# One region border instead of two, TensorE matmuls behind three norms, merged gate rows, and a reordered input stage with its low halves on VectorE

**Trace summary.** The page is one execution under the profiler, slowest core; times in us unless marked ns, Lnnn a source line. Parts: engine busy times, 40 slices in busy tenths (PEclk is TensorE's granted clock), DMA queues, the critical chain, the costliest instruction groups (busy, mean ns, idle before and its releaser), DMA issues. The chain is left out here.

```text
span 2663.0 us, 30985 instructions
## 1 busy us (share of the span) xinstructions
PE 2510.7 (94%) x12166; PEld 1990.8 (75%) x12166; DVE 1434.6 (54%) x2076; ACT 1022.9 (38%) x1529; POOL 386.7 (15%) x342
## 2 busy tenths in 40 slices
PE   8989899998999999999988889999999988999997
PEld 5667786776788888777878768877767756787775
DVE  5576354544466643673334556677342374776733
ACT  5772435344432222453234543222243374322223
POOL 4544310010100000000054320000110132000001
PEclk9999899999999999999988999999999998999999
DMA  6323205330233233222210012222322201222231
GB/s 192 128 80 126 74 1 193 119 103 24 79 103 100 95 88 97 87 94 73 87 29 13 32 56 87 87 93 86 111 95 95 95 1 56 71 88 94 85 114 54
DMA packets 98175, 225.66 MB, mean 85 GB/s; under 512 B 28265, under 2 KB 44921, under 8 KB 96971
## 3 DMA queue, kind: packets, MB, share of 16 engines
q1 hardware_dynamic: 84920, 206.65, 24.1%
q10 hardware_dynamic: 13112, 17.04, 2.0%
HBM read 215.46 MB, written 13.43 MB: 86 GB/s over the span
## 5 line engine op out<-in xcount | busy, mean ns | idle before, releaser
L235 DVE TENSOR_TENSOR w_low<-w_raw,w_high 128x1024 fp32r<-128x1024 f32 (+2 forms) x337 | 402.5, 1196 | 785.8 <-ACT w_high L225 785.3
L297 PE MATMUL bank<-x_high,w_high 128*128 128x512 f32 x1840 | 746.6, 406 | 32.6 <-DVE x_low L511 19.5
L298 PE MATMUL bank<-x_low,w_high 128*128 128x512 f32 x1840 | 733.6, 399 | 0.0
L299 PE MATMUL bank<-x_high,w_low 128*128 128x512 f32 x1840 | 730.4, 397 | 0.0
L225 ACT ACTIVATE w_high<-w_raw 128x1024 fp32r<-128x1024 f32 (+2 forms) x380 | 385.9, 1019 | 584.2 <-PE bank L299 465.1
L297 PEld LDWEIGHTS bank<-x_high,w_high 128*128 128x128 f32 x1840 | 349.4, 190 | 139.0 <-issue 50.2
L298 PEld LDWEIGHTS bank<-x_low,w_high 128*128 128x128 f32 x1840 | 349.6, 190 | 86.9 <-issue 5.5
L299 PEld LDWEIGHTS bank<-x_high,w_low 128*128 128x128 f32 x1840 | 349.1, 190 | 85.8
L297 PE MATMUL bank<-f_high,w_high 128*128 128x512 f32 x528 | 209.5, 397 | 0.8 <-DVE w_low L235 0.8
L298 PE MATMUL bank<-f_low,w_high 128*128 128x512 f32 x528 | 209.1, 396 | 0.0
L299 PE MATMUL bank<-f_high,w_low 128*128 128x512 f32 x528 | 208.3, 395 | 0.0
(11 more groups left out here) (627 smaller groups left out, 3606.9 us busy)
## 6 DMA issues: line engine op xcount, KB each, us to landing
w_raw<-in_ffn_in_dram SPq DMA_DIRECT2D x132, 512.0 KB, 3.2
w_raw<-in_ffn_out_dram SPq DMA_DIRECT2D x48, 512.0 KB, 3.5
w_raw<-in_gdn_in_dram SPq DMA_DIRECT2D x24, 512.0 KB, 3.2
w_raw<-in_mix_in_dram SPq DMA_DIRECT2D x22, 512.0 KB, 3.7
w_raw<-in_ffn_out_dram SPq DMA_DIRECT2D x24, 384.0 KB, 3.1
w_raw<-in_swa_qk_dram SPq DMA_DIRECT2D x12, 512.0 KB, 3.2
bias_rows<-bias_row ACTq DMA_DIRECT2D x4, 1280.0 KB, 14.1
w_raw<-in_mix_gate_a_dram SPq DMA_DIRECT2D x8, 512.0 KB, 3.2
```

What stands on the lines that cost most here:

```text
L235: (on or self.nc.vector).tensor_tensor(self.low[c % SPLIT][:, 0:w], self.raw[c % RAW][:, 0:w], self.high[c % SPLIT][:, 0:w].bitcast(F32), ...
L297: nc.tensor.matmul(out, wh, high[:, k, :], start=first + at == 0, stop=False)
L298: nc.tensor.matmul(out, wh, low[:, k, :], start=False, stop=False)
L299: last = nc.tensor.matmul(out, wl, high[:, k, :], start=False, stop=first + at == depth - 1)
```

**Starting point.**

| what | value |
|---|---|
| time, median of 3 runs | 2656.96 us (2652.69 to 2657.08) |
| profiled execution: its own time, its span | 2665.16 us, 2663.0 us |
| TensorE matmul busy (PE) | 2510.7 us, 94% |
| VectorE / ScalarE / GpSimd busy | 1434.6 / 1022.9 / 386.7 us |
| granted TensorE clock, mean | 0.971 |
| a low half on VectorE (L235) | 337 times, mean 1196 ns |
| a low half on GpSimd (L235) | 43 times, mean 2508 ns |

**Reference program.**

```python
# first block: one input projection, gates, and the merge of two recurrent branches
h = rms_norm(x, norm_mix_g[l])
proj = h @ w_in[l] + b_in[l]
y_a = rwkv7_branch(proj[..., :cb0], ...) @ w_branch_a[l]
y_b = rglru_branch(proj[..., cb0:cb1], proj[..., cb1:cb2], ...) @ w_branch_b[l]
merged = (sigmoid(proj[..., cb2:cg1]) * y_a + sigmoid(proj[..., cg1:]) * y_b)
x = x + merged @ w_mix_out[l]
x = x + cross_attention(rms_norm(x, norm_x_g[l]), rms_norm(mem, norm_mem_g[l]), w_cq[l], w_ckv[l], w_co[l])
x = x + conv_ffn(rms_norm(x, norm_ffn_g[l]), ...)
# second block: two layers; the even mixer has 2 x 6 gate columns b_a and a_a
q_a, k_a, v_a, z_a, b_a, a_a, q_b, k_b, v_b = split(x @ w_in, EVEN_SPLITS)
beta = sigmoid(b_a)
g = -exp(a_log) * softplus(a_a + dt_bias)
...
h = layer_norm(ALPHA * h + mix, ln_g[layer, 0], ln_b[layer, 0])
ffn = conv_ffn_2(h, ...)
h = layer_norm(ALPHA * h + ffn, ln_g[layer, 1], ln_b[layer, 1])
```

**Change tried.**

- Region ends: semaphores get fixed numbers, alternately from two ranges; GpSimd clears a region's range after its block, and no second meeting follows.
- Layer norms: six matmuls on constants are put behind the statistics of three of the four layer norms; their result is not used.
- Gate rows: the two sums of 6 rows (24 matmuls each) become one of 12 rows; the second six rows are then moved by a DMA.
- Input stage: all low halves on VectorE, at the end of each block's work; small products, the edge inverse and its transfers one or two blocks later; the waits for stores of the gates and of the inverse leave the region.
- Merge region: the memory's halves come ahead of the first weight chunks, in other raw buffers.

```diff
+@contextmanager
+def own_semaphores(nc, names):
+    STAGES[0] += 1
+    SEMAPHORES[0] += 1
+    numbers = range(LOWEST, LOWEST + len(names)) if SEMAPHORES[0] % 2 else range(PAST - len(names), PAST)
+    sems = [nc.alloc_semaphore(f"{name}_{STAGES[0]}", num=n) for name, n in zip(names, numbers)]
+    yield sems
+    nc.gpsimd.sem_clear(numbers)
+    for sem in sems:
+        nc.release_semaphore(sem)
...
-    with nc.Block(no_gpsimd_drain=True) as block:
-        yield block, dict(zip(names, sems, strict=True))
-    nc.clear_and_free_semaphores(sems)
-    nc.all_engine_barrier(sem_only=True)
+    with own_semaphores(nc, names) as sems:
+        with nc.Block(no_gpsimd_drain=True) as block:
+            yield block, dict(zip(names, sems, strict=True))
...
+    def pe_awake(self, out, C, count):
+        for _ in range(count):
+            self.nc.tensor.matmul(out, C["over_d"][:], C["restart"][:], start=True, stop=True)
...
+            norm_a.pe_stats(pe, C, 0)
+            norm_a.pe_awake(norm_a.centre, C, 6)
...
+            norm_b.pe_stats(pe, C, 0)
             if odd:
+                norm_b.pe_awake(norm_b.centre, C, 6)
...
+            sp.wait_ge(R["solved"], 1)
+            sp.dma_start(keep["solved_flat"].rearrange("b m s t -> (b m) (s t)"), SOL[:]).then_inc(
+                keep["solved_out"], 16)
...
-                if i in (5, 7, 9, 11):
+                if i in (6, 8, 10, 12):
...
-                if i in (22, 24):
-                    part = (i - 22) // 2
+                if i in (24, 25):
+                    part = i - 24
...
-            W.split_high(act, 1 + SPLIT)
+            W.split_high(act, 3 + SPLIT)
...
+            W.split_low(dve, 3 + SPLIT)
             dve.wait_ge(R["rstd_ok"], 2)
...
-                if 27 <= i < 32:
-                    solve(1 + 6 * (i - 27), 7 + 6 * (i - 27))
+                if 28 <= i < 34:
+                    solve(1 + 5 * (i - 28), 6 + 5 * (i - 28))
...
+                W.split_low(dve, min(W.ahead(name, n), W.end("mix_gate_b") + SPLIT - 1))
...
-                W.split_low(pool, W.ahead(name, n), nc.gpsimd)
...
+            sp.wait_ge(R["mem_low"], 4)
+            sp.wait_ge(R["mem_sq"], 1)
+            W.load(sp, c0 + SPLIT + 1)
...
+            W.split_high(act, c0 + SPLIT)
             for i, half in enumerate(keep["mem"]):
...
-            for i in range(2):
-                o6 = slice(i * GDN_HEADS, (i + 1) * GDN_HEADS)
-                for k in range(ND):
-                    out = PS[6 + i][0:GDN_HEADS, :]
+            for k in range(ND):
+                out = PS[6][0:2 * GDN_HEADS, :]
+                nc.tensor.matmul(out, C["ba_high"][:, k, :], high[:, k, :], start=k == 0, stop=False)
+                nc.tensor.matmul(out, C["ba_high"][:, k, :], low[:, k, :], start=False, stop=False)
+                gates = nc.tensor.matmul(out, C["ba_low"][:, k, :], high[:, k, :], start=False, stop=k == ND - 1)
...
+            act.dma_start(z[:], gate_rows[GDN_HEADS:2 * GDN_HEADS, :]).then_inc(R["z_moved"], 16)
```

More of the change, by code:

```diff
@@ L96 @@
 STAGES = [0]
+SEMAPHORES, LOWEST, PAST = [0], 124, 256
+@contextmanager
[8 more added lines that the diff above has]
+        nc.release_semaphore(sem)
 @contextmanager
 def stage(nc, *names):
-    STAGES[0] += 1
-    sems = [nc.alloc_semaphore(f"{name}_{STAGES[0]}") for name in names]
-    with nc.Block(no_gpsimd_drain=True) as block:
-        yield (block, *sems)
-    nc.clear_and_free_semaphores(sems)
-    nc.all_engine_barrier(sem_only=True)
+    with own_semaphores(nc, names) as sems:
+        with nc.Block(no_gpsimd_drain=True) as block:
+            yield (block, *sems)
 @contextmanager
@@ L453, in pe_centre, with pe_stats @@
             self.S["centre_ok"], 1)
-    def pe_stats(self, pe, C):
+    def pe_awake(self, out, C, count):
+        for _ in range(count):
+            self.nc.tensor.matmul(out, C["over_d"][:], C["restart"][:], start=True, stop=True)
+    def pe_stats(self, pe, C, before):
+        self.spare_free(pe)
+        self.pe_awake(self.e2, C, before)
         pe.wait_ge(self.S["sum_ok"], ND - 6)
         self.nc.tensor.matmul(self.e1, C["over_d"][:], self.sum[:], start=True, stop=False)
-        self.spare_free(pe)
         pe.wait_ge(self.S["squares_ok"], ND - 2)
@@ L782, in mixer_region @@
                 "spans", "crossed", "at", "bt", "kt", "rt", "keys", "keys_copied", "keys_out", "keys_in", "product", "step",
-                "solved", "solved_out", "mask_in", "covered", "score", "rows", "row_out", "tables", *(f"out{b}" for b in range(4)),
+                "solved", "mask_in", "covered", "score", "rows", "row_out", "tables",
                 "lam_act", "lam_dve", *FOLD) as (block, R):
@@ L802, in _ @@
             W.load(sp, W.end("mix_gate_b") + SPLIT)
-            for b in range(4):
-                sp.wait_ge(R[f"out{b}"], 16 * 2 * ND // 4)
+            sp.wait_ge(R["solved"], 1)
+            sp.dma_start(keep["solved_flat"].rearrange("b m s t -> (b m) (s t)"), SOL[:]).then_inc(
+                keep["solved_out"], 16)
         landed = 16 * (len(early) + len(constants))
@@ L822, in _ @@
                 W.sums(pe, PS, name, [(n, 0)], high, low)
-                if i in (5, 7, 9, 11):
-                    k = (i - 5) // 2
+                if i in (6, 8, 10, 12):
+                    k = (i - 6) // 2
                     pe.wait_ge(R["conved"], k + 1)
@@ L922, in ahead_of @@
                     nc.scalar.activation(falling[:, j, :], falling[:, j, :], ACT.Exp, scale=rate).then_inc(R["falls"], 1)
-                if i == 24:
+                if i == 27:
                     act.wait_ge(R["rest"], NA)
                     act.dma_start(level_mask[:], A["level_mask"]).then_inc(R["mask_in"], 16)
-                if i == 25:
+                if i == 26:
                     act.wait_ge(R["keys"], 2)
@@ L936, in ahead_of @@
                             R["keys_out"], 16)
-                if i == 26:
+                if i == 27:
                     act.wait_ge(R["keys_out"], 16 * B)
                     act.dma_start(SOL[:], keep["keys_flat"].rearrange("b m s t -> (b m) (s t)")).then_inc(R["keys_in"], 16)
[L940 to L948, removed]
             for i, (name, n) in enumerate(blocks):
                 ahead_of(i)
-                W.split_high(act, W.ahead(name, n))
+                W.split_high(act, min(W.ahead(name, n), W.end("mix_gate_b") + SPLIT - 1))
                 W.evacuated(act, name, n)
@@ L974, in _ @@
                     m = ND * of + n
+                    if m == 3:
+                        act.wait_ge(R["rest"], NA)
                     if m >= 4:
-                        act.wait_ge(R[f"out{m % 4}"], 16 * (m // 4))
+                        act.wait_ge(keep["gates_out"][m % 4], 16 * (m // 4))
                     nc.scalar.activation(gate[m % 4][:], p[:], ACT.Sigmoid, bias=C["b_gates"][:, m:m + 1]).then_inc(
@@ L979, in _ @@
                     act.wait_ge(R["raw_read"], i + 1)
-                    act.dma_start(gates[of][:, n, :], gate[m % 4][:]).then_inc(R[f"out{m % 4}"], 16)
+                    act.dma_start(gates[of][:, n, :], gate[m % 4][:]).then_inc(keep["gates_out"][m % 4], 16)
                 if i == 0:
@@ L1185, in _ @@
                     crossing()
-                if i == 27:
+                if i == 28:
                     dve.wait_ge(R["keys_in"], 16)
-                if 27 <= i < 32:
-                    solve(1 + 6 * (i - 27), 7 + 6 * (i - 27))
-                if i == 31:
+                if 28 <= i < 34:
+                    solve(1 + 5 * (i - 28), 6 + 5 * (i - 28))
+                if i == 33:
                     dve.wait_ge(R["step"], EDGE - 2)
                     nc.vector.memset(SOL[:, 0:EDGE * EDGE:EDGE + 1], 1.0).then_inc(R["solved"], 1)
+                W.split_low(dve, min(W.ahead(name, n), W.end("mix_gate_b") + SPLIT - 1))
             dve.wait_ge(R["crossed"], 1)
@@ L1198, in _ @@
                 fold.pool(pool, k)
-            pool.wait_ge(W.low_done, 3)
             def gate_input(k):
@@ L1298, in _ @@
         def _(sp):
-            W.load(sp, c0 + SPLIT + 1)
             sp.dma_start(g_lora[:], A["g_lora"]).then_inc(R["g_in"], 16)
             sp.dma_start(SA[:], gates[0]).then_inc(R["a_in"], 16)
+            sp.wait_ge(R["mem_low"], 4)
+            sp.wait_ge(R["mem_sq"], 1)
+            W.load(sp, c0 + SPLIT + 1)
             sp.wait_ge(R["mem_low"], ND)
@@ L1413, in _ @@
         def _(act):
-            W.split_high(act, c0 + SPLIT)
             act.wait_ge(keep["mem_in"], 32)
@@ L1517, in _ @@
             steps = Steps(dve, R["own"])
-            W.split_low(dve, c0 + SPLIT)
             for j in range(NA):
@@ L1527, in _ @@
                         R["mem_low"], 1)
+            W.split_low(dve, c0 + SPLIT)
             def scaled(j):
@@ L1939, in _ @@
         def _(sp):
+            sp.wait_ge(keep["solved_out"], 16)
+            for b in range(P // EDGE):
```

(47 more changed lines are left out.)

**Predicted.** The prediction took TensorE, busy 94% of the span, as the bound. Its terms, 12 + 2 + 5.8 + 4.5 + 4.5, made some 29 us and a likeliest time of 2628 us, range 2612 to 2646.

**After the run.** Change in run time: -1.7%.

The changed kernel takes 2610.5 us (2609.21 to 2615.0, four runs) against 2657.0 us: the ratio is 0.9826, 95% interval 0.9805 to 0.9848, so it is faster by 46.5 us. The forecast was 2628 us with a range from 2612 to 2646, so the direction was right and the gain lies past the end of the range. The profiled execution took 2615.0 us itself, 4.5 us above the median; its span is 2613.1 us. The profiled execution of the kernel before lay 8.2 us above its own median, so a difference between the two traces is that of one pair of executions.

The account below looks back on a forecast made before the run.

Parts of the forecast that it names:

- 12 of waits: Input stage: about 12 of 19 us of TensorE's waits for GpSimd's low halves and the keys' operands come back.
- 2 of clock: Input stage: some 2 us more from the clock, which stood at 0.84 behind such a wait.
- the moved stores: Moving the stores was expected to give about 0.
- The second meeting: Region borders: an estimated 0.5 us saved at each of nine borders, 4.5 us.
- The rival, VectorE as the new bound: Input stage: 30-odd low halves add about 40 us to VectorE, TensorE's waits grow, about 2664 us; chance of slower 0.04.
- The norms' term: Layer norms: six new matmuls keep TensorE busy, so matmuls behind three waits run faster, 1.5 us each, 4.5 us.
- the gate rows: Gate rows: 24 matmuls fall away on TensorE at 0.24 us each, 5.8 us.
- The merge region's new order: Merge stage: its changed order was expected to give about 0.

**Why the prediction fell short.**

**The main cause.** The kernel became 46.5 us faster above all because the input stage lost its waits and, with them, its stretches at the lower clock: with the low halves back on GpSimd and the old order back (small products and edge inverse at their old blocks, five chunks split ahead, the region waiting for its gate stores), the changed kernel took 2640.0 us, about 28 of the 46.5 us came back, and the stage took 282.5 instead of 251.8 us. The forecast put this stage at 14 us, 12 of waits and 2 of clock. That term was mis-sized by half or more, and it is the step that failed: between the traces before and after, the stage lost 25.1 us of idle time and 9.6 us of slower matmuls. The rest of the miss is some 8 to 10 us that no run assigns; against them stand the 4.5 us that the forecast gave the norms and that did not come, so two errors partly cancelled.

**What was missed in the stage: the clock.** The forecast gave the clock some 2 us, from one stretch at 0.84. But the same 1222 matmuls of the stage kept TensorE busy for 253.5 us before and 243.9 us after, 9.6 us less. Stretches at 0.91, 0.89 and 0.87 all went to 1.00. A granted clock of 0.83 in 20 us is a mixture of the two levels, 1.2 and 2.4 GHz: behind a wait the matmuls start 0.43 us apart, then 0.23 us. Each wait of 4.4 to 5.1 us that the kernels with one part undone have in this stage came with such a stretch at 0.83. With only five instead of seven weight chunks split ahead, one wait of 4.4 us came back, and the stage became 7.6 us longer: 4.3 us of idle and 3.3 us of slower matmuls. With the low halves alone back on GpSimd it was a wait of 5.1 us, with 4.8 us of idle and 1.8 us of slower matmuls. So waits cost their length and between 0.4 and 0.8 of it again. The forecast took two thirds of the waits' length and little of the second part.

**What was missed: waits that stood under other names in the list of TensorE's waits.** The stage's idle time was 33.0 us, not the 19 us of its two large waits, and it fell to 7.9 us, of which 5.3 us are the first load. The two large waits went almost whole, 18.8 us where 12 were forecast. The wait for the branch gates (2.9 us) went, and the one at the border behind the stage fell from 5.3 to 2.4 us. The forecast put the moved stores at nothing; with the old input stage and its waits for the gate stores put back that border took 4.1 us, so they are worth up to 1.7 us there. The second meeting, put back alone, made it 3.0 us.

**Low halves or order?** Both, and neither alone. In stage time, putting the low halves back on GpSimd cost 6.6 us, the old order alone 14.0 us, both together 30.7 us. The key products show how two causes share one wait: it was 9.4 us before, 5.1 us with the halves on GpSimd in the new order, 4.4 us with the halves on VectorE in the old order, and 0.2 us with neither old part. A third wait, near 265 us in the kernel before, needed both old parts. Before, in order of time:

```profile
263.38 0.09 DVE L1192 MEMSET edge_inverse<- 128x32 f32 x1
...
263.50 0.33 ACTq L942 DMA_DIRECT2D first_solved_flat<-edge_inverse  x1
263.92 1.06 ACT L225 ACTIVATE w_high<-w_raw 128x1024 fp32r<-128x1024 f32 x1 [3.28 <-DVE edge_inverse L1192]
...
265.06 2.35 POOL L235 TENSOR_TENSOR w_low<-w_raw,w_high 128x1024 fp32r<-128x1024 f32 x1 [5.96 <-ACT w_high L225]
...
267.55 0.77 PE L297 MATMUL bank<-x_high,w_high 128*128 128x512 f32 x1 [5.17 <-POOL w_low L235]
```

ScalarE stood until the edge inverse was finished, because the store of it was next in its own queue; so the high half came late, GpSimd took 2.35 us for the low half, and TensorE sat for 5.17 us. Either the halves on VectorE or the new order was enough to remove this wait: neither kernel with one part undone has it.

**The rival, VectorE as the new bound, was wrong for a reason that the rows can show.** The forecast saw VectorE as the engine that could become the bound, and counted some 40 us of additional low halves against it (the 39 that moved make 47 us at its 1196 ns). Its busy time in the stage stayed where it was, 166.6 before and 165.8 us after. The rest of its work shrank as GpSimd lost the low halves. VectorE's groups in the stage (instructions, busy us, mean ns, idle time), before:

```profile
L1157 DVE TENSOR_TENSOR raw<-bank,rstd 128x512 f32<-128x512 f32 x38 | 25.6, 684 | 79.0 <-PE bank L299 58.1 <-ACT rstd L373 20.5 <-ACT gate L977 0.4
L1635 DVE TENSOR_TENSOR edge_part<-edge_inverse 128x30 f32<-128x30 f32 (+14 forms) x30 | 20.4, 679 | 5.7 <-DMA edge_inverse<-first_keys_flat 4.9
L741 DVE SCALAR_TENSOR_TENSOR xb<-raw,conv_b_w,xb 128x511 f32<-128x511 f32 (+2 forms) x12 | 19.1, 1592 | 0.4
L1044 DVE SCALAR_TENSOR_TENSOR mixed<-raw,mu,mixed 128x511 f32<-128x511 f32 x14 | 17.6, 1257 | 6.7 <-ACT mixed L970 6.7
```

After the change:

```profile
L247 DVE TENSOR_TENSOR w_low<-w_raw,w_high 128x1024 fp32r<-128x1024 f32 x41 | 53.6, 1310 | 29.1 <-ACT w_high L237 28.9
L1166 DVE TENSOR_TENSOR raw<-bank,rstd 128x512 f32<-128x512 f32 x38 | 25.9, 686 | 35.8 <-PE bank L311 31.0 <-ACT rstd L385 4.8
L1053 DVE SCALAR_TENSOR_TENSOR mixed<-raw,mu,mixed 128x511 f32<-128x511 f32 x14 | 10.7, 763 | 0.0
...
L1645 DVE TENSOR_TENSOR edge_part<-edge_inverse 128x30 f32<-128x30 f32 (+14 forms) x30 | 9.9, 331 | 3.8 <-DMA edge_inverse<-first_keys_flat 3.0
L756 DVE SCALAR_TENSOR_TENSOR xb<-raw,conv_b_w,xb 128x511 f32<-128x511 f32 (+2 forms) x12 | 9.9, 825 | 0.4
```

The three groups that read both inputs from SBUF halve or nearly so (1592 to 825, 1257 to 763, 679 to 331 ns); the group that reads one input from a PSUM bank stays (684, 686 ns). With the low halves back on GpSimd in the new order, the first two were 1262 and 1406 ns again. These means mix instructions that met GpSimd with others that did not. In the kernel before, the same instruction took 0.74 us with GpSimd idle and 2.29 us when it started behind a low half of GpSimd, and it ended 0.55 us after that:

```profile
164.14 0.74 DVE L1044 SCALAR_TENSOR_TENSOR mixed<-raw,mu,mixed 128x511 f32<-128x511 f32 x1
...
172.20 2.40 POOL L235 TENSOR_TENSOR w_low<-w_raw,w_high 128x1024 fp32r<-128x1024 f32 x1 [11.78 <-ACT w_high L225]
172.86 2.29 DVE L1044 SCALAR_TENSOR_TENSOR mixed<-raw,mu,mixed 128x511 f32<-128x511 f32 x1 [3.54 <-ACT mixed L970]
```

The Trainium skill, in the section "1. Specifications" of "GPSIMD Engine Reference", says that GpSimd's SBUF interfaces are shared with VectorE, with contention for VectorE instructions that have two SBUF inputs; the traces agree, and add the sizes. So VectorE's load could not be forecast by adding 1196 ns per half: the move gave back as much as it cost.

**The norms' term was 4.5 us and is zero as far as the traces show.** The forecast expected the six unused matmuls to keep the clock up, and so to save 1.5 us behind each of three waits. It took the slower matmuls behind the norms' waits from the trace, and they were real: with the six matmuls left out, the clock in the 20 us behind a norm was 0.83, with them 1.00. But without them the kernel took 2612.1 us, the same ratio of 0.9826. Behind the wait, TensorE takes one normalized row block at a time, and VectorE delivers one every 2.27 us in both kernels; the nine matmuls of a block need about 2.1 us at full clock (nine steps of 0.23 us). Faster matmuls only wait for the next block, and the slower ones catch up: the 25th matmul group starts 26.24 us behind the statistics without the six and 26.25 us with them. The drop in the list of waits, 19.5 to 6.2 us, is no gain either: the six matmuls fill 5.3 us of each wait and are unused work.

**The two small terms.** The 48 matmuls of the gate rows took 11.1 us (first start 1235.9, last 1246.8, one step of 0.23), the 24 that are left take 5.6 us: 5.5 us saved, forecast 5.8. No run undoes them alone, and the region that holds them became only 3.3 us shorter between the two traces. The merge region's new order, forecast at about nothing, was not undone alone either; that region became 1.0 us shorter. The second meeting was forecast at 0.5 us for each of nine borders, 4.5 us; put back, it added 0.5 or 0.6 us at five of the six borders where a wait shows, 2.6 us in all. The kernel with it took 2616.2 us, in an overlapping interval, so the total is not resolved.

**What stays open.** With the old input stage put back the kernel is still 18 us faster than before. The gate rows make 5.5 us of that and the meetings 3 to 5 us; 8 to 10 us are left without a cause that a run shows. In the traces they lie in two regions that nobody forecast, 5.5 us each: the first recurrence (114.8 us before, 109.3 after) and the window region (70.5 and 65.0 us). In both it is above all TensorE's busy time for the same matmuls that fell, from 107.0 to 100.8 and from 60.3 to 56.4 us, with the granted clock of the region at 0.98 instead of 0.93 and at 0.92 instead of 0.87. The first recurrence before, then after:

```profile
286.50:401.30 114.80, 106.98 (x995) 98.33 (x995) 57.88 (x105) 39.14 (x69) 24.94 (x20) 0.93 0.04 11
```

```profile
251.80:361.10 109.30, 100.78 (x995) 92.71 (x995) 57.01 (x105) 39.12 (x69) 24.97 (x20) 0.98 0.07 19
```

The first recurrence starts at a clock of 0.68 in its first 20 us before, and 0.91 after. With the old input stage put back it still took 108.9 us, and with the second meeting put back 108.3 us, so neither alone explains it; the meeting ahead of it was 5.3 us long before, 4.1 and 3.0 us in those two. The window region took 64.2 and 66.9 us in them. No run has both put back, and only one execution of the kernel before was traced, one 8.2 us above the median, so a part of these 11 us may be scatter between executions.

**What to carry to other kernels.**

Price a wait of the bounding engine with the clock that follows it, and read the stage's whole idle time and its busy time for the same matmuls, not only its longest waits. But give a price to slow matmuls only where they set the pace: behind a norm whose rows come one by one, the row's cadence does, and keeping the engine busy buys nothing. When an elementwise operation moves away from GpSimd, look first at how much VectorE's own two-input instructions are stretched beside it.

**What the runs showed of the hardware that was not expected.**

VectorE's instructions with two SBUF inputs took up to twice their time on average while GpSimd computed the low halves (825 against 1592 ns, 331 against 679 ns), a single one three times (0.74 against 2.29 us), and those with a PSUM input were untouched (684 against 686 ns); moving 39 halves to VectorE left its busy time in the stage unchanged, 165.8 against 166.6 us. A wait of 4.4 us made a stage 7.6 us longer when its matmuls restarted at the lower of the two clock levels.
